# State-space output tables built in the input projections and kept in DRAM, with earlier operands for the output projection

## The chip, the cores and the metric

The kernel runs on one core of a Trainium2 chip. The core has a matrix engine (PE; its weight loads are shown apart as PEld), three engines for elementwise work (DVE, ACT, POOL), a queue engine (SP) that issues most transfers, and 16 DMA engines that carry them; ACT issues transfers too. The metric is the device time of one execution in microseconds (us); the time of a kernel is the median of its runs.

## The reference

A two-layer encoder over 1,040 rows (16 learned rows and 1,024 given ones) of width 1,024. The even layer computes one input projection that feeds two groups: attention with 8 heads, and a state-space layer; both are gated, put side by side and sent through `w_out_even`. The odd layer is an mLSTM block. The part that matters is the state-space layer, per direction:

```python
a_bar = jnp.exp(a * dt)
b_bar = ((a_bar - 1.0) / a)[..., None] * lax.complex(b_re, b_im)
bu = jnp.einsum('blgp,gnp->blgn', ug, b_bar)
_, states = lax.associative_scan(_linear_combine, (a_seq, bu), axis=1, reverse=reverse)
y = y + jnp.einsum('blgn,gpn->blgp', states, c).real.reshape(bsz, l, S5_WIDTH)
...
y = jax.nn.gelu(y)
y = y * jax.nn.sigmoid(y @ w_glu + b_glu)
```

There are 64 groups (`G`) of 16 channels (`GP`) with 64 complex states (`NS`) in each of two directions.

## The kernel before

The program is a row of stages, each a block with its own buffers; all engines meet between them: `front` (norm, input projection, rotary positions, gates; 0 to about 476 us), `s5_states`, `heads` (attention, beside the scan on POOL), `s5_outputs` (870 to 1019), `s5_glu`, `project_rows` for the even layer (from 1136), the stages of the odd layer, and `project_rows` again.

In `front` a unit is 128 output columns: 8 units of u, then keys and values, then for each head a query unit and two gate units a and b. PE runs 72 products for a unit in three column pieces into one of two PSUM regions; the region is wanted again two units later. POOL splits the weights of a later unit into a high and a low part. ACT evicts u into `staged` and stores it with one transfer a unit into `u_d`, laid out `[group, channel, s, chunk]`. DVE normalises queries (`normalise`) and multiplies gates (`gate`). DVE has also made the powers `pw_out` and the matrices `B` and `C` of the state-space layer in the middle of this stage.

A time step is written as `8 * chunk + s`: 130 chunks (`CH`) of 8 steps (`T`). `s5_states` loads u with one transfer for each s and each eight groups, 16 partitions each, builds input tables on DVE and multiplies. `s5_outputs` goes over eight turns of eight groups (`GB`). For each turn:

- DVE builds the output table in two halves (`complex_table`, six operations each: powers times `C`), and puts `B` apart by direction in `b_apart`.
- PE forms the lag matrices from table and `b_apart` (`lags(n)`: 16 products, 32 instructions, into four PSUM tiles `ends` and `zero` that hold one turn).
- DVE copies them into `kt`, of which there is one buffer, so the copies of a turn wait until the windows of the turn before are loaded.
- SP spreads `kt` to `toe` by eight transfers, one for each s (`windows(n)`), and loads u by eight (`load_u(n)`).
- ACT and POOL gather the scan's states for the turn into `rhs`.
- PE multiplies `toe` with u and the table with the states (`mix(n)`) into one of four PSUM tiles a group; ACT evicts them through the gelu, stores y with eight transfers, then gathers for the turn after the next.

The order on PE is written out by hand:

```python
lags(0)
lags(1)
for n in range(NB):
    if n + 2 < NB:
        lags(n + 2)
    mix(n)
```

`project_rows` computes its product over the first half of `cat` (the attention's part) for all rows, then over the second. Its weights are loaded row by row into `w_raw` and its input by quarters into `x_raw`; ACT copies them to the high part, POOL (weights) and DVE (input) make the low part, and PE starts when the high parts of the first weight row and the first input tile are there.

Of the kernel before, what the change touches and what calls it, by code (L numbers as in the profile page):

```python
# [18 lines left out]
D = 1024  # L19
L = 1040  # L20
META = 16
P = 128
# [80 lines left out]
def trunk(nc, a, out):  # L103
    outer = ExitStack()
    Stage.finished = []
    with outer:
# [3 lines left out]
        def dram(name, *shape, dtype=F32):  # L110
            return nc.dram_tensor(f"{name}_d", shape, dtype).ap()
        d = dict(
            res=dram("res", L, D), part=dram("part", NT, P, D), u=dram("u", G, GP, T, CH), y=dram("y", G, GP, T, CH),
# [3 lines left out]
            kt=dram("kt", MH, P, NT, MK),  # L117
            bm=dram("bm", 2, MH, L), ends=dram("ends", 2, MH, 2, NT), hh=dram("hh", 2 * KC, P, L),
# [15 lines left out]
        s5_glu(nc, a, c, d)  # L134
        with ExitStack() as with_h:
            sh = Stage(nc, with_h)
            h = [sh.sb(n, [P, KC, L], F32R) for n in ("h_hi", "h_lo")]
            project_rows(nc, a, d, c, a["w_out_even"], d["cat"], 0, ROWS, h=h)
            units, count = odd_units()
            weights = UnitWeights(nc, sh, [2 if kind in "qk" else KC for kind, _, _ in units] + [KC] * (4 * KC - 2))  # L140
            hs, sz0 = sh.sb("hs", [P, NT, MV]), sh.sb("sz0", [P, 2, L])
# [166 lines left out]
for _m in (112, 112, 128, 112, 112, 128, 112, 112, 112):  # L308
    ROWS.append((sum(n for _, n in ROWS), _m))
LAST_ROWS = [(META + i * P, P) for i in range((L - META) // P)]  # L310
# [12 lines left out]
def project_rows(nc, a, d, c, w_out, cat, layer, tiles, out=None, h=None):  # L323
# [9 lines left out]
    with stage(nc) as s:  # L333
        x = h if more else [s.sb(n, [P, HK, L], F32R) for n in ("x_hi", "x_lo")]
        w = [s.sb(n, [P, HK, D], F32R) for n in ("w_hi", "w_lo")]
        wr = s.sb("w_raw", [P, 2, D])
        xr = s.sb("x_raw", [P, HK, W])
# [7 lines left out]
        wl = [s.sem(f"w_loaded{b}") for b in range(2)]  # L345
        wh_done, wl_done, w_used = s.sem("w_hi_done"), s.sem("w_lo_done"), s.sem("w_used")
        xl = [s.sem(f"x_loaded{b}") for b in range(NQ)]
# [20 lines left out]
        with nc.Block() as block:  # L368
            @block.sync
            def _(sp):  # L370
# [322 lines left out]
def complex_table(nc, do, out, tmp, pw, x, sign, groups=GB):  # L693

    v, tt = nc.vector, nc.vector.tensor_tensor
# [9 lines left out]
    do.free(tt(tmp[:, 0], p(0), y(1), ALU.mult))  # L705
    do(tt(tmp[:, 1], p(1), y(0), ALU.mult))
    if sign > 0:
        return tt(out[:, 1], tmp[:, 0], tmp[:, 1], ALU.add)
    flat = [z.rearrange("p g s q -> p (g s q)") for z in (out[:, 1], tmp[:, 0], tmp[:, 1])]
    return v.scalar_tensor_tensor(flat[0], flat[1], -1.0, flat[2], ALU.mult, ALU.subtract)  # L710


def s5_states(nc, c, d, t):

    with stage(nc) as s:
# [13 lines left out]
        uv = d["u"].rearrange("g p s c -> s p g c")  # L729
        with nc.Block() as block:  # L730
            @block.sync
            def _(sp):
                for n in range(G // GB):
                    if n >= 2:
                        sp.wait_ge(loaded[n % 2], 16 * T * (n // 2))
                    g = slice(n * GB, (n + 1) * GB)
                    for j in range(T):
                        sp.dma_start(us[j * GP:(j + 1) * GP, g, :], uv[j][:, g, :]).then_inc(loaded[n % 2], 16)

            @block.vector  # L740
            def _(dve):
                do = Steps(dve, steps)
                do.free(nc.vector.memset(t["Z"][:, 0, :, :], 0.0))
                with do.loop(G // GB // 2, 12) as i:
                    for b in range(2):
# [4 lines left out]
                        do(complex_table(nc, do, table[:, b], tmp,  # L750
# [5 lines left out]
            def _(pe):  # L756
# [3 lines left out]
                for nb in range(G // GB):  # L760
# [11 lines left out]
                    pe.wait_ge(loaded[b], 16 * T * (nb // 2 + 1))  # L772
# [52 lines left out]
def s5_outputs(nc, c, d, t, vt):  # L825
# [6 lines left out]
    with stage(nc) as s:  # L832
# [5 lines left out]
        tmp = t["pw_in"][:, :, :, :].rearrange("p e q g -> p (e q g)").rearrange(  # L838
            "p (n h s f) -> p n h s f", n=2, h=GB // 2, s=T)
        kt = s.sb("kt", [GP, GB, K])  # L840
# [7 lines left out]
        built = s.sem("table_built")  # L848
# [6 lines left out]
        uv = d["u"].rearrange("g p s c -> s p g c")  # L855
        yv = d["y"].rearrange("g p s c -> s p g c")
        with nc.Block() as block:
            @block.sync
            def _(sp):
                def load_u(n):  # L860
                    if n >= 2:
                        sp.wait_ge(done, (n - 1) * GB)
                    for j in range(T):
# [3 lines left out]
                def windows(n):  # L867
# [3 lines left out]
                    for j in range(T):  # L871
                        off = (T - 1 - j) * GP
                        sp.dma_start(toe[j * GP:(j + 1) * GP, n % 2, :, :],
                                     kt[:, :, off:off + P]).then_inc(windowed[n % 2], 16)
                load_u(0)
                load_u(1)
                windows(0)
                windows(1)
                for n in range(2, NB):
                    load_u(n)  # L880
                    windows(n)

            @block.vector
            def _(dve):
# [3 lines left out]
                do.free(v.memset(apart[:, :, :, :, :], 0.0))  # L888
                do(v.tensor_tensor(diag[:, :, :], t["skip"][0:GP, :].unsqueeze(2).broadcast_to([GP, G, GP]),
                                   c["ident"][0:GP, 0:GP].unsqueeze(1).broadcast_to([GP, G, GP]), ALU.mult))  # L890

                def tables(n):
# [3 lines left out]
                    do.free(v.tensor_copy(apart[f, n % 2, :, :, 0:GP], t["B"][f, :, g, :]))  # L896
                    do.free(v.tensor_copy(apart[r, n % 2, :, :, 32:32 + GP], t["B"][r, :, g, :]))
                    for m in range(2):
                        if n >= 4:
                            dve.wait_ge(done, (n - 4) * GB + HALF * (m + 1))  # L900
                        half = slice(n * GB + m * HALF, n * GB + (m + 1) * HALF)
                        do(complex_table(nc, do, table[:, n % 4, :, m * HALF:(m + 1) * HALF], tmp,
# [23 lines left out]
            def _(pe):  # L926
# [37 lines left out]
                for n in range(NB):  # L964
                    if n + 2 < NB:
                        lags(n + 2)
# [2146 lines left out]
```

## Time and profile before

| | us |
|---|---|
| runs | 2755.52, 2761.51, 2766.86 |
| median | 2761.51 |
| profiled execution, its own time | 2767.62 |
| its span, first to last instruction | 2765.8 |
| PE busy in the span | 2509.6 (91%) |
| DVE, ACT, POOL busy | 1379.3 (50%), 1015.8 (37%), 1104.6 (40%) |

Busy shares are averages over stages with different limits; a stage is read by what its PE waits for. "Idle before" a group of instructions, in brackets in the order of time, names what ended the idle time.

### The profile page before, as it was taken

To read this page: it belongs to the slowest core of one execution; us is meant where nothing else is said; L and a number is where in the kernel's file an instruction comes from. 1 tells how busy PE (TensorE), PEld (TensorE's weight loads), DVE (VectorE), ACT (ScalarE), POOL (GpSimd) and SP (SyncE) were. 2 spreads that over 40 slices of the span, in tenths; PEclk is the share of its full clock that TensorE was granted. 3 is DMA by queue.
4 is the path that set the end of the run, shared out by engine and by line. 5 is a ranking of instruction groups with operands and counts; after the bars stand their busy time and mean duration, and the time that the engine had idled before them with its cause. 6 is when DMAs were issued, how large, how long until landed. Compare 5 with 4: busy or idle time off the path is not lost. (4 is left out here: it accounts for less than half of the span.)

```text
span 2765.8 us, 40593 instructions
## 1 busy us (share of the span) xinstructions
PE 2509.6 (91%) x15206; PEld 2169.5 (78%) x15206; DVE 1379.3 (50%) x2092; ACT 1015.8 (37%) x2146; POOL 1104.6 (40%) x1114
## 2 busy tenths in 40 slices
PE   6999998789996859799799999899998899999798
PEld 5988887678885658677588888777777689999687
DVE  6554334767776925414554453555555542222314
ACT  4232221766674332223223223356556420000331
POOL 3444441077674224402153553443343255554320
PEclk9999999989998879999899999999999899999899
DMA  6323332401101563445423343452533265442544
GB/s 165 109 69 108 106 101 77 66 25 48 47 31 39 102 158 118 141 156 159 118 89 127 116 155 119 135 178 93 172 126 131 84 231 174 141 140 93 184 167 152
DMA packets 272199, 328.30 MB, mean 119 GB/s; under 512 B 46068, under 2 KB 220814, under 8 KB 270870
## 3 DMA queue, kind: packets, MB, share of 16 engines
q1 hardware_dynamic: 236150, 247.62, 29.9%
q10 hardware_dynamic: 35872, 78.26, 7.6%
q8 instruction: 118, 1.93, 0.3%
q14 instruction: 59, 0.48, 0.1%
HBM read 212.75 MB, written 103.55 MB: 114 GB/s over the span
## 5 line engine op out<-in xcount | busy, mean ns | idle before, releaser
L1048 POOL TENSOR_TENSOR w_hi<-w_raw,ones 128x512 fp32r<-128x512 f32 (+1 forms) x232 | 282.1, 1216 | 775.6 <-PE r L1059 341.2
L1059 PE MATMUL r<-h_lo,w_hi 128*128 128x264 f32 (+1 forms) x1200 | 395.5, 330 | 7.4 <-PEq L2437 7.4
L1059 PE MATMUL r<-h_hi,w_lo 128*128 128x264 f32 (+1 forms) x1200 | 386.8, 322 | 0.0
L1059 PE MATMUL r<-h_hi,w_hi 128*128 128x264 f32 (+1 forms) x1200 | 386.2, 322 | 0.0
L1050 POOL TENSOR_TENSOR w_lo<-w_raw,w_hi 128x512 fp32r<-128x512 f32 (+1 forms) x232 | 343.3, 1480 | 18.2
L1059 PEld LDWEIGHTS r<-h_lo,w_hi 128*128 128x128 f32 x1200 | 226.9, 189 | 28.9 <-issue 9.9
L1059 PEld LDWEIGHTS r<-h_hi,w_hi 128*128 128x128 f32 x1200 | 227.0, 189 | 21.3 <-issue 2.4
L1059 PEld LDWEIGHTS r<-h_hi,w_lo 128*128 128x128 f32 x1200 | 226.8, 189 | 17.6
L445 POOL TENSOR_TENSOR w_lo<-w_raw,w_hi 128x512 fp32r<-128x512 f32 x64 | 86.9, 1384 | 212.2 <-ACT w_hi L521 212.0
L1749 PE MATMUL o<-v,prob 116*116 116x129 f32 (+1 forms) x1296 | 166.1, 274 | 0.3 <-ACT prob L1799 0.3
L1059 PE MATMUL x<-h_lo,w_hi 128*128 128x264 f32 (+1 forms) x432 | 156.1, 361 | 6.9 <-POOL w_lo L1050 6.9
L1749 PEld LDWEIGHTS o<-v,prob 116*116 116x116 f32 (+1 forms) x1296 | 158.3, 180 | 3.9 <-ACT prob L1799 0.5
L815 POOL TENSOR_TENSOR scan<-Z,step 128x256 f32<-128x256 f32 x130 | 96.4, 742 | 153.1 <-POOLq L186 109.0
L1059 PE MATMUL z<-h_lo,w_hi 128*128 128x264 f32 (+1 forms) x384 | 147.2, 383 | 6.8 <-PEq L186 4.7
L1059 PE MATMUL x<-h_hi,w_lo 128*128 128x264 f32 (+1 forms) x432 | 140.1, 324 | 0.0
L1059 PE MATMUL x<-h_hi,w_hi 128*128 128x264 f32 (+1 forms) x432 | 139.9, 324 | 0.0
L3042 DVE TENSOR_TENSOR buffer<-buffer 128x1040 f32<-128x1040 f32 x16 | 25.6, 1603 | 217.0 <-ACT buffer L3016 217.0
L1059 PE MATMUL z<-h_hi,w_hi 128*128 128x264 f32 (+1 forms) x384 | 128.0, 333 | 0.0
L1059 PE MATMUL z<-h_hi,w_lo 128*128 128x264 f32 (+1 forms) x384 | 127.7, 333 | 0.0
L1059 PE MATMUL r<-xc_hi,w_lo 128*128 128x264 f32 (+1 forms) x384 | 123.3, 321 | 0.0
L1059 PE MATMUL r<-xc_lo,w_hi 128*128 128x264 f32 (+1 forms) x384 | 123.2, 321 | 0.0
L1059 PE MATMUL r<-xc_hi,w_hi 128*128 128x264 f32 (+1 forms) x384 | 123.1, 321 | 0.0
(372 smaller groups left out, 6236.2 us busy)
## 6 DMA issues: line engine op xcount, KB each, us to landing
w_raw<-in_w_in_even SPq DMA_DIRECT2D x72, 256.0 KB, 2.9
w_raw<-in_w_in_odd SPq DMA_DIRECT2D x64, 256.0 KB, 3.4
w_raw<-in_w_ogate SPq DMA_DIRECT2D x64, 256.0 KB, 2.8
v_d<-vs ACTq DMA_DIRECT2D x8, 1152.0 KB, 4.2
us<-u_d SPq DMA_DIRECT2D x128, 65.0 KB, 3.2
xc_d<-xc ACTq DMA_DIRECT2D x8, 1040.0 KB, 6.5
qk_d<-qk ACTq DMA_DIRECT2D x16, 520.0 KB, 2.7
sz_d<-sz SPq DMA_DIRECT2D x8, 1040.0 KB, 6.8
```

Of the source, the lines that this page charges most:

```text
L445: nc.gpsimd.tensor_tensor(w[1][:, at % HK, cols], wr[:, at % 2, cols], w[0][:, at % HK, cols].bitcast(F32), ALU.subtract).then_inc(wl_done, 1)
L815: do(tt(tmp[:, :, :, :], now.broadcast_to([P, 2, 2, G]), t["step"][:, :, :].rearrange("p (o q) g -> p o q g", o=2), ALU.mult))
L1048: self.nc.gpsimd.tensor_tensor(hi, raw, one, ALU.mult).then_inc(self.hi_done, 1)
L1050: self.nc.gpsimd.tensor_tensor(lo, raw, hi.bitcast(F32), ALU.subtract).then_inc(self.split, 1)
L1059: ins = self.nc.tensor.matmul(bank[:, 0:n], w[:, u % self.buffers, k, :], z[:, off:off + n], start=(first and k == 0 and w is self.hi and ...
L1749: last = nc.tensor.matmul(o_slot(w)[0:m, :], sb[0:kn, n % NB, k, i * m:(i + 1) * m], vt[0:kn, k, g, :], start=(k == 0), stop=(k == NT - 1))
L3042: do(v.tensor_tensor(og[:, b, :], og[:, b, :], cz[:, b, :], ALU.mult))
```

## The change

- The output tables are built in `front`, on DVE, half a table behind each gate unit (two behind the first), in a spare buffer and in `staged`, which is free by then; SP stores them to `tab_d`. `s5_outputs` loads a whole table with one transfer; it has no table work on DVE.
- `u_d` is laid out `[s, channel, group, chunk]`. ACT stores a unit with eight transfers, one for each group. `s5_states` and `s5_outputs` load eight groups with one transfer of 128 partitions.
- `kt` has two buffers, in partitions 0 and 32. The copies of a turn wait for the windows of two turns before.
- PE forms the lags of four turns ahead of the first `mix`. Those of turns 4 to 7 stand where they stood, ahead of `mix(2)` to `mix(5)`.
- The windows of turn 0 are issued by SP (even s) and ACT (odd s). For later turns SP issues the windows first, then u, then the table of two turns ahead.
- POOL's gather waits until `b_apart` is filled for two turns.
- The first two weight rows and the first group of x of the even layer's `project_rows` are loaded into one buffer (`ahead`) at the end of `s5_glu`'s SP queue. The same buffer holds `hs` and `sz0` of the odd layer.

```diff
-            res=..., u=dram("u", G, GP, T, CH), ...
+            res=..., u=dram("u", T, GP, G, CH), ...
+            tab=dram("tab", G // GB, P, 2, 2, GB // 2 * T * GP),
...
 def front
-                            act.dma_start(uv[u], st[:, b, :, :]).then_inc(u_stored[b], 16)
+                            for g in range(GB):
+                                act.dma_start(uv[u * GB + g], st[g * GP:(g + 1) * GP, b, :, :]).then_inc(u_stored[b], 16)
...
+                    if u - 5 in gate_at:
+                        store_tables(u - 5)
...
+                def build(n):
+                    if n == 0:
+                        dve.wait_ge(v_turned, 3 * KV)
+                        dve.wait_ge(u_stored[1], 16 * GB * (KC // 2))
+                    if n >= 2:
+                        dve.wait_ge(tab_stored[n % 2], 16 * (n // 2))
+                    half = slice(n * HG, (n + 1) * HG)
+                    do(complex_table(nc.vector, do, tabs[n % 2].rearrange("p (q g s f) -> p q g s f", q=2, g=HG, s=T), ttmp,
+                                     t["pw_out"][:, :, :, half].rearrange("p s q g -> p q s g"),
+                                     t["C"][:, :, half, :], -1, HG))
+                    dve.sem_inc(tabled, 1)
...
                     if kind in "ab":
                         gate(u)
+                        for one in made_after[u]:
+                            build(one)
...
 def s5_outputs
-        kt = s.sb("kt", [GP, GB, K])
+        kt = s.sb("kt", [32 + GP, GB, K])
...
-                    for j in range(T):
-                        sp.dma_start(us[j * GP:(j + 1) * GP, n % 2, :, :],
-                                     uv[j][:, n * GB:(n + 1) * GB, :]).then_inc(u_loaded[n % 2], 16)
+                    sp.dma_start(us[:, n % 2, :, :], uv[:, n * GB:(n + 1) * GB, :]).then_inc(u_loaded[n % 2], 16)
...
+                def load_table(n):
+                    if n >= 4:
+                        sp.wait_ge(done, (n - 3) * GB)
+                    sp.dma_start(table[:, n % 4].rearrange("p q g s f -> p (q g s f)"),
+                                 d["tab"][n].rearrange("p q h x -> p (q h x)")).then_inc(tab_loaded[n % 4], 16)
...
-                        if n and m == 0:
-                            dve.wait_ge(windowed[(n - 1) % 2], 16 * T * ((n - 1) // 2 + 1))
+                        if n >= 2 and m == 0:
+                            dve.wait_ge(windowed[n % 2], 16 * T * (n // 2))
...
-                tables(0)
                 for n in range(1, NB):
-                    tables(n)
+                    if n >= 2:
+                        set_b_apart(n)
                     lags(n - 1)
...
+                        if m == 0:
+                            pe.wait_ge(set_apart, n + 1)
+                            pe.wait_ge(tab_loaded[n % 4], 16 * (n // 4 + 1))
                         if at == 0:
-                            pe.wait_ge(built, 2 * n + h + 1)
                             if n:
                                 pe.wait_ge(lag_copied, 2 * n - 1 + h)
...
-                lags(0)
-                lags(1)
+                for n in range(4):
+                    lags(n)
                 for n in range(NB):
-                    if n + 2 < NB:
+                    if n >= 2 and n + 2 < NB:
                         lags(n + 2)
                     mix(n)
...
+                act.wait_ge(lag_copied, 2)
+                for j in range(1, T, 2):
+                    off = (T - 1 - j) * GP
+                    act.dma_start(toe[j * GP:(j + 1) * GP, 0, :, :], kt[0:GP, :, off:off + P]).then_inc(windowed[0], 16)
...
 def s5_glu
+                for b in range(2):
+                    sp.dma_start(given["w"][:, b, :], w_out[b]).then_inc(given["w_loaded"][b], 16)
+                for q in range(4):
+                    k = slice(q * KC // 4, (q + 1) * KC // 4)
+                    sp.dma_start(given["x"][:, k, :], cat[:, k, 0:FIRST_COLS]).then_inc(given["x_loaded"][q], 16)
...
 def project_rows
-                load_w(0)
-                load_x(0, 0, 0)
-                load_w(1)
-                for q in range(1, NQ):
-                    load_x(0, 0, q)
+                if not given:
+                    load_w(0)
+                    load_x(0, 0, 0)
+                    load_w(1)
+                    for q in range(1, NQ):
+                        load_x(0, 0, q)
```

The SP queue from the entry of `s5_outputs` on, before the change (`us` is u, `toe` the windows; a count is of transfers in a row):

```order
L864 DMA us<-u_d 16x8x130 x16
L873 DMA toe<-kt 16x8x128 x16
L864 DMA us<-u_d 16x8x130 x8
L873 DMA toe<-kt 16x8x128 x8
L864 DMA us<-u_d 16x8x130 x8
```

And the same place of the changed kernel, where `tab` is a table:

```order
L880 DMA tab<-tab_d 128x2048
L866 DMA us<-u_d 128x1040
L880 DMA tab<-tab_d 128x2048
L866 DMA us<-u_d 128x1040
L880 DMA tab<-tab_d 128x2048 x2
L874 DMA toe<-kt 16x8x128 x20
L866 DMA us<-u_d 128x1040
L880 DMA tab<-tab_d 128x2048
L874 DMA toe<-kt 16x8x128 x8
L866 DMA us<-u_d 128x1040
L880 DMA tab<-tab_d 128x2048
```

Four tables stand ahead of the first windows; table n + 2 stands behind the windows and the u of turn n.

DVE in `front`, two gate units and the start of the next query, before the change (`work<-work,r` is a gate piece, `scratch` holds the rotary tables):

```order
L1587 TENSOR_TENSOR work<-work,r_42 128x264
L1587 TENSOR_TENSOR work<-work,r_42 128x512
L1587 TENSOR_TENSOR work<-work,r_42 128x264
L1587 TENSOR_TENSOR work<-work,r_43 128x264
L1587 TENSOR_TENSOR work<-work,r_43 128x512
L1587 TENSOR_TENSOR work<-work,r_43 128x264
L1570 TENSOR_TENSOR work<-work,scratch 128x1040
```

The same place of the changed kernel, from the last piece of the first gate unit on:

```order
L1620 TENSOR_TENSOR work<-work,r_41 128x264
L711 TENSOR_TENSOR staged<-pw_out,C 128x512
L712 TENSOR_TENSOR staged<-pw_out,C 128x512
L713 TENSOR_TENSOR table<-staged 128x512
L714 TENSOR_TENSOR staged<-pw_out,C 128x512
L715 TENSOR_TENSOR staged<-pw_out,C 128x512
L716 TENSOR_TENSOR table<-staged 128x512
L1620 TENSOR_TENSOR work<-work,r_42 128x264
L1620 TENSOR_TENSOR work<-work,r_42 128x512
L1620 TENSOR_TENSOR work<-work,r_42 128x264
L711 TENSOR_TENSOR staged<-pw_out,C 128x512
L712 TENSOR_TENSOR staged<-pw_out,C 128x512
```

Six operations stand behind the last piece of each gate unit, ahead of the next unit's gate or query.

SP at the end of `s5_glu` and the entry of `project_rows`, before the change (`gate<-gb_d` is the last load of `s5_glu`):

```order
L1937 DMA gate<-gb_d 128x1040
...
L382 DMA w_raw<-in_w_out_even 128x1024
L376 DMA x_raw<-cat_d 128x2x352
L382 DMA w_raw<-in_w_out_even 128x1024
L376 DMA x_raw<-cat_d 128x2x352 x3
L382 DMA w_raw<-in_w_out_even 128x1024 x4
```

The same place of the changed kernel, where lines 1988 and 1991 are in `s5_glu` and line 390 is in `project_rows`:

```order
L1984 DMA gate<-gb_d 128x1040
L1988 DMA ahead<-in_w_out_even 128x1024 x2
L1991 DMA ahead<-cat_d 128x2x352 x4
...
L390 DMA ahead<-in_w_out_even 128x1024 x4
```

The six first loads moved from behind the meeting of the engines to ahead of it.

## Rows read from the trace of the kernel before

**Rows 1.** Stretches: us, busy PE, PEld, DVE, ACT, POOL, clock, DMA share, GB/s

```profile
30.00:470.00 440.00, 439.63 (x2725) 393.53 (x2724) 220.59 (x250) 126.48 (x217) 176.27 (x136) 1.00 0.34 98
922.00:977.00 55.00, 50.09 (x454) 41.22 (x452) 52.24 (x80) 24.16 (x41) 16.98 (x8) 0.94 0.57 117
```

**Rows 2.** Order of time, PE in `s5_outputs`: start, length, line, what, idle before

```profile
882.91 0.29 PE L937 MATMUL lag_zero<-C,B 128*16 128x16 f32 x4 [15.53 <-DVEq L905]
...
890.63 0.26 PE L937 MATMUL lag_zero<-C,B 128*16 128x16 f32 x4
...
897.75 0.27 PE L937 MATMUL lag_zero<-C,B 128*16 128x16 f32 x4 [6.29 <-DVE kt L918]
...
917.00 0.49 PE L957 MATMUL yp<-us,toe 128*128 128x130 f32 x2
...
922.56 0.27 PE L937 MATMUL lag_zero<-C,B 128*16 128x16 f32 x4
...
928.66 0.49 PE L957 MATMUL yp<-us,toe 128*128 128x130 f32 x2
```

**Rows 3.** Order of time, DVE at the start of `s5_outputs`

```profile
870.60 1.34 DVE L888 MEMSET b_apart<- 128x1536 f32 x1 [2.91 <-PEq L1655]
...
877.12 2.29 DVE L702 TENSOR_TENSOR pw_in<-pw_out,C 128x512 f32<-128x512 f32 x1
...
883.55 0.69 DVE L703 TENSOR_TENSOR pw_in<-pw_out,C 128x512 f32<-128x512 f32 x1
...
896.23 0.62 DVE L914 COPY kt<-lags 16x448 f32<-16x448 f32 x1
...
897.63 0.62 DVE L914 COPY kt<-lags 16x448 f32<-16x448 f32 x1
```

**Rows 4.** Transfers of the whole run: count, KB each, median us to landing

```profile
toe<-kt SPq DMA_DIRECT2D x64, 64.0 KB, 2.6
...
scratch<-in_rope SPq DMA_DIRECT2D x1, 1040.0 KB, 6.4
```

**Rows 5.** Order of time, SP: issues of one turn's windows

```profile
927.09 5.53 SPq L873 DMA_DIRECT2D toe<-kt  x8
```

**Rows 6.** Order of time, ACT in `s5_outputs`: evictions and stores of y

```profile
922.67 0.28 ACT L1000 ACTIVATE v<-yp 128x130 f32<-128x130 f32 x1 [0.39 <-PE yp L959]
922.98 3.92 ACTq L1004 DMA_DIRECT2D y_d<-v  x8
...
930.82 0.57 ACT L1000 ACTIVATE v<-yp 128x130 f32<-128x130 f32 x3
...
988.91 0.28 ACT L1000 ACTIVATE v<-yp 128x130 f32<-128x130 f32 x1 [0.39 <-PE yp L959]
```

**Rows 7.** Order of time, PE in `mix(6)`, after idling

```profile
997.12 0.80 PE L957 MATMUL yp<-us,toe 128*128 128x130 f32 x2 [4.75 <-ACT v L1000]
...
998.59 0.64 PE L957 MATMUL yp<-us,toe 128*128 128x130 f32 x2
...
999.88 0.64 PE L957 MATMUL yp<-us,toe 128*128 128x130 f32 x2
```

**Rows 8.** Order of time, entry of the even `project_rows`: SP, ACT, PE

```profile
1136.77 0.34 SPq L382 DMA_DIRECT2D w_raw<-in_w_out_even  x1
...
1141.93 0.50 ACT L530 ACTIVATE h_hi<-x_raw 128x352 fp32r<-128x352 f32 x1 [10.70 <-DMA x_raw<-cat_d]
...
1143.52 2.87 PE L454 MATMUL slot<-w_hi,h_hi 128*112 128x512 f32 x6 [13.55 <-ACT w_hi L521]
```

**Rows 9.** Order of time, DVE in `front`, one cycle of three units

```profile
374.48 1.74 DVE L1570 TENSOR_TENSOR work<-work,scratch 128x1040 f32<-128x1040 f32 x1 [11.09 <-ACT work L1327]
...
387.79 1.84 DVE L1587 TENSOR_TENSOR work<-work,r 128x264 f32<-128x264 f32 x3
...
398.99 0.43 DVE L1587 TENSOR_TENSOR work<-work,r 128x264 f32<-128x264 f32 x1 [2.02 <-ACT work L1345]
...
410.50 1.74 DVE L1570 TENSOR_TENSOR work<-work,scratch 128x1040 f32<-128x1040 f32 x1 [11.09 <-ACT work L1327]
```

More of the change, by code:

```diff
@@ L320, in load_rows, with project_rows @@
     return 16
-def project_rows(nc, a, d, c, w_out, cat, layer, tiles, out=None, h=None):
+def project_rows(nc, a, d, c, w_out, cat, layer, tiles, out=None, h=None, given=None):
     HK, SL, HQ = KC, 3, 2
@@ L847, in s5_outputs @@
         u_loaded = [s.sem(f"u_loaded{b}") for b in range(2)]
-        built = s.sem("table_built")
+        tab_loaded, set_apart = [s.sem(f"table_loaded{b}") for b in range(4)], s.sem("b_set_apart")
         gathered = [s.sem(f"states_gathered{b}") for b in range(2)]
@@ L887, in _, with set_b_apart @@
                 f, r = slice(0, NS), slice(NS, P)
[L888 to L892, printed above, removed]
+                def set_b_apart(n):
                     g = slice(n * GB, (n + 1) * GB)
@@ L895, in tables @@
                         dve.wait_ge(lag, 2 * (n - 1))
[L896 to L902, printed above, removed]
-                                         t["pw_out"][:, :, :, half].rearrange("p s q g -> p q s g"),
-                                         t["C"][:, :, half, :], -1, HALF))
-                        dve.sem_inc(built, 1)
+                    v.tensor_copy(apart[f, n % 2, :, :, 0:GP], t["B"][f, :, g, :])
+                    v.tensor_copy(apart[r, n % 2, :, :, 32:32 + GP], t["B"][r, :, g, :]).then_inc(set_apart, 1)
+                do(v.memset(apart[:, :, :, :, :], 0.0))
+                set_b_apart(0)
+                set_b_apart(1)
+                do(v.tensor_tensor(diag[:, :, :], t["skip"][0:GP, :].unsqueeze(2).broadcast_to([GP, G, GP]),
+                                   c["ident"][0:GP, 0:GP].unsqueeze(1).broadcast_to([GP, G, GP]), ALU.mult))
                 def lags(n):
@@ L1099, in front @@
     ready = (3, 7, 9)
+    HG = GB // 2
+    NX = 2 * G // GB
+    made_after = {u: [] for u in gates}
+    for n in range(NX):
+        made_after[gates[max(n - 1, 0)]].append(n)
     def made_at(u, p):
@@ L1187, in _, with store_tables @@
                 load_given(sp, a, dict(a=a_in, d=d_rows, log_dt=logdt, loaded=params))
-                for u in range(2, len(units) + 4):
+                def store_tables(u):
+                    for n in made_after[u]:
+                        sp.wait_ge(tabled, n + 1)
+                        sp.dma_start(d["tab"][n // 2, :, :, n % 2, :], tabs[n % 2].rearrange("p (q x) -> p q x", q=2)).then_inc(tab_stored[n % 2], 16)
+                for u in range(2, len(units) + 5):
                     if u < len(units):
```

96 lines of the change are left out of this document (56 added, 40 removed).

## The prediction

> **What bounds the kernel now.** I read the busy time by stretch first, then the order of time on each engine where TensorE (PE) waits. From 30 to 470 us, the input projections of `front`, PE is busy 439.63 of 440 us while DVE has 220.59 and POOL 176.27 [rows 1]: PE sets the pace there and DVE, ACT and POOL have room. In `s5_outputs` it is otherwise. In a stretch of 55 us of its steady turns DVE is busy 52.24 us [rows 1], because it builds two half tables for each turn (a turn is one `n`: eight groups). PE's first lag product starts at 882.91, after 15.53 us of waiting for DVE's table, and the first `mix` at 917.00 [rows 2]. From there the last eviction of turn 0 (922.67) to that of turn 5 (988.91) is 66.2 us, 13.2 a turn [rows 6], where PE alone needs 6.10 us of lags (922.56 to 928.66) and 5.56 of mix (917.00 to 922.56), 11.7 together [rows 2]. The third place is the entry of `project_rows` for the even layer: its first transfer is issued at 1136.77, the first operand is used at 1141.93, and PE's first product stands at 1143.52, 13.55 us idle [rows 8].
>
> **The change, part by part.**
>
> *Start of `s5_outputs`.* Before, DVE starts at 870.60 with the memset, then copies, then six operations for a half table [rows 3]. Now six operations per half table are gone from here; PE's first lags need the table by transfer and `apart`. Four `apart` copies and a 1.34 us memset are done well before a transfer lands. One table is 128 rows of 8 KB, 1,024 KB. No such load is in the trace; the nearest is the `in_rope` load, 1,040 KB of the same shape, 6.4 us from issue to landing [rows 4]. So table 0 is there at 870.60 + 6.4 = 877.0, and lags 0 starts 5.9 us earlier than 882.91. Lags 0 ran from 882.91 to about 891.4 (the eighth group begins at 890.63 and takes 0.76, a warm group by 6.10 / 8) [rows 2]: 8.5 us with slow first groups, and I keep that. Before, lags 1 then waited 6.29 us for DVE's copies, which stood behind the next tables [rows 2]. A half's copies take 1.40 us (896.23 to 897.63) [rows 3], less than half a lags pass, 3.05, so with no tables in DVE's queue lags 1 to 3 follow without a gap: 877.0 + 8.5 + 3 x 6.1 = 903.8 is the first mix, against 917.00. That is **13.2 us**, and one more lags pass is behind it than before.
>
> What must be there by 903.8 is late by nothing I can see: windows 0 can be issued when both halves of lags 0 are copied, 885.5 + 1.4 = 886.9; four transfers each on SP and ACT at 5.53 / 8 = 0.69 us [rows 5] and 2.6 us to land [rows 4] give 892. The split over two queues would save 2.8 us of issue, but lags 1 to 3 hide it: worth nothing. The second lag buffer matters here: with it DVE copies lags 1 before windows 0 have landed. Bounds: if the other five loads issued behind table 0 share its bandwidth, it can be as late as all 5.1 MB. Nothing prices that in this stretch; 4 us late takes 4 from the 13.2. If it lands like a 2.6 us small transfer, 3.8 more is gained.
>
> *The turns.* I count from the end of mix 0, E. ACT's order is as before: its eight y transfers begin at 922.98 and the next eviction only comes at 930.82, after the gather [rows 6], which is E + 8.3. Mix 1 now follows mix 0 at once, so PE fills four PSUM tiles and idles from E + 2.8 to E + 8.6. After 4.75 us of such idling the next groups ran 1.29 us apart (998.59 to 999.88) [rows 7], not 0.69; four of them end mix 1 at E + 13.8. Table 4 is issued when mix 0 is done, behind eight windows (5.53 us) and one u load: E + 6.3, landing at E + 12.7. Lags 4 to E + 19.9, mix 2 to E + 25.5. From now on every table is issued 6.3 us after the mix two before it and lands 6.4 us later: table 5 at 13.8 + 12.7 = 26.5 (a stall of 1.0), so mix 3 ends at 38.2; table 6 at 38.2; mix 4 ends at 49.9; table 7 at 50.9 (stall 1.0); mix 5 ends at 62.6. Against 66.2 that is **3.6 us**. The tail from mix 5 is the same in both. The beat thus goes from DVE to PE, with ACT and the table transfer close behind: that is why removing 52 busy us of 55 from DVE gives little here. Bounds: no stall for a table saves 2.0 more; a table landing 4.2 us later in each of four turns costs up to 16.8.
>
> *Projection's operands.* Two weight rows and the first group of x are loaded at the end of `s5_glu`'s queue, one unit before its end. ACT can then start where SP issued its first load: 1141.93 - 1136.77 = **5.1 us** [rows 8]. PE's first product moves with it, since its wait is for ACT's `w_hi`; the chain behind it (POOL's low part, weight row 2) hangs on ACT and moves too. Between nothing, if weight row 2 holds PE up, and 6.
>
> *Hidden work.* In `front`, 16 half tables of six DVE operations, 16 stores on SP, and u stored by eight ACT issues instead of one. A half table is 6 x 0.69 = 4.2 us [rows 3]. A cycle of three units is 36.0 us (374.48 to 410.50); DVE's normalising ends at 387.79, the last gate piece starts at 398.99, and DVE idles to 410.50 [rows 9]. One build fits after the first gate, one in the 11 us after the second. The gates' PSUM is wanted two units later. Cost nothing; uncovered it would be 16 x 4.2 = 67 us. Eight ACT issues are 3.9 us by the y stores (922.98 to the gather behind it, 930.82 less two gathers of about 2) [rows 6]; a u unit lasts over 11 us and ACT is busy 126 of 440 [rows 1]: nothing. Fewer u loads in `s5_states` move nothing, since DVE's tables set that stage.
>
> **Sum.** 13.2 + 3.6 + 5.1 = 21.9 us. The profiled execution took 2767.6 us (span 2765.8), 6 above the median of 2761.5; taken from the median this gives **2740**.
>
> **Rivals.**
>
> *Slow tables.* If 1 MB beside y, windows and u lands in 10.6 instead of 6.4 us, the start loses 4.2 and the four turns up to 16.8: 21.9 - 21.0 leaves 1, so 2761. For it: DMA is already busy 0.57 in the turns [rows 1] and a table adds 1 MB to each. Against: the new u load is one transfer of long rows in place of eight of 520 B runs, and three lags passes cover the start. Half of it, 2750, is more likely than all.
>
> *No stall at all.* Tables land in 5 us, and ACT's gap in mix 1 costs no slow groups: 3.6 becomes 8, so 2735.
>
> *Slower: DVE's builds hold PE in `front`.* POOL splits weights there, and a DVE operation issued while POOL copied took 2.29 us instead of 0.69 [rows 3]. If all six did, a build is 13.7 us; two with 16.8 us of other DVE work in a cycle make 44 of 36.0, so eight cycles lose 8 us each: 2740 + 64 = 2804, less what the two units of slack take. It decides from a build of (36.0 - 16.8) / 2 = 9.6 us. Against: 2.29 is the wait for one POOL copy of 2 us, and POOL is busy only 176 of 440 us [rows 1]; with all of a unit's POOL work (176 / 440 x 12 = 4.8 us) ahead of it a build is 9.0, still under 9.6.
>
> The Trainium skill, "SBUF — State Buffer", section "Who interferes with whom", states that a DVE instruction with two SBUF inputs contends with a GpSimd instruction that reads SBUF, and that the one to issue second is blocked until the first is done. By that rule the build would be the 9.0 us just worked out; the 2.29 us row agrees with it, and it is the reason that this rival has a chance at all.
>
> *Only part of it happens.* The turns stay at 13.2 because ACT takes DVE's place: 21.9 - 3.6 = 18.3, 2743. Inside my range.
>
> **How the numbers follow.** Forecast (with the last rival) 0.60; no stall 0.17; slow tables, half to all of it, 0.19; builds in the way 0.04. About 0.5% (14 us) is what a measurement of this kernel tells from no change; the three runs lie 11 us apart. Below 2747.7 lie the forecast, no stall and a part of the slow tables: faster 0.82. Within 0.5%: the rest of the slow tables and run to run scatter, 0.14. Slower 0.04. The range goes from no stall with a fast run, 2735 - 6 = 2729, to half the slow tables with a slow one, 2753.
>
> **What would show it.** First mix about 33 us after the stage's start instead of 47; ACT's last eviction of turn 5 about 62 us after that of turn 0; lags 5 and 7 waiting a microsecond for `tab`; PE idle about 6 us inside mix 1; PE's first projection product 5 us earlier after the last of `s5_glu`; no new PE idle in `front`. The prediction is wrong if `tab` lands late enough to stall every lags pass, if ACT's issues grow with DMA traffic, or if DVE's normalising slips behind the builds.

## The result, and the profile after

The changed kernel takes 2751.8 us (median of 6 runs, 2747.45 to 2753.0) where the kernel before took 2760.69 (six runs beside it): a ratio of 0.9968, interval 0.9953 to 0.9983, so 4.7 to 13 us faster, 8.9 by the medians. One of the six runs of the kernel before took 3652.64 us, which nothing on record explains; without it their median is 2759.86 and the gain 8.1 us. The 2751.8 us is inside the forecast range, but of the 21.9 us forecast it has 8.9. The profiled execution took 2747.45 us, its span is 2745.6.

I read the trace in the order of the prediction. By stretches (us, busy PE, PEld, DVE, ACT, POOL, clock, DMA share, GB/s), to set beside [rows 1]:

```profile
30.00:470.00 440.00, 438.95 (x2729) 392.59 (x2727) 315.60 (x347) 126.54 (x219) 190.69 (x136) 1.00 0.42 117
922.00:977.00 55.00, 46.18 (x421) 38.00 (x420) 11.95 (x28) 21.29 (x36) 14.88 (x8) 0.97 0.73 174
```

`front` is as full on PE as before, with 95 us more on DVE. In the turns of `s5_outputs` DVE has fallen from 52.24 to 11.95 of 55 us, as forecast, and PE has not risen: it fell from 50.09 to 46.18. So something else ends the waits. The order of time on PE there, which answers to [rows 2]:

```profile
873.19 0.27 PE L945 MATMUL lag_zero<-C,B 128*16 128x16 f32 x4 [7.76 <-DMA tab<-tab_d]
...
899.94 0.49 PE L965 MATMUL yp<-us,toe 128*128 128x130 f32 x2
...
916.66 0.80 PE L965 MATMUL yp<-us,toe 128*128 128x130 f32 x2 [8.40 <-ACT v L1009]
...
932.51 0.49 PE L965 MATMUL yp<-us,toe 128*128 128x130 f32 x2 [2.14 <-ACT v L1009]
...
946.63 0.49 PE L965 MATMUL yp<-us,toe 128*128 128x130 f32 x2 [1.98 <-ACT v L1009]
...
962.66 0.49 PE L965 MATMUL yp<-us,toe 128*128 128x130 f32 x2 [2.47 <-ACT v L1009]
```

`lag_zero` and `lags` are the lag products, `yp` is `mix`. The start came as forecast. DVE's first step is now at 868.64:

```profile
868.64 1.34 DVE L907 MEMSET b_apart<- 128x1536 f32 x1 [2.90 <-PEq L1702]
```

So the first `mix` (899.94) stands 31.3 us behind it and not 46.4 [rows 2, 3]. After that every long idle time of PE ends with an eviction of ACT, 8.40 us in turn 1, about 2 in each of turns 2 to 5, 8.32 in turn 6 and 2.81 in turn 7. ACT, which answers to [rows 6]:

```profile
905.61 0.28 ACT L1009 ACTIVATE v<-yp 128x130 f32<-128x130 f32 x1 [0.39 <-PE yp L967]
905.92 6.68 ACTq L1013 DMA_DIRECT2D y_d<-v  x8
912.65 3.80 ACT L997 ACTIVATE rhs<-Z 64x1040 f32<-64x1040 f32 x2 [6.76 <-issue]
916.35 0.74 ACT L1009 ACTIVATE v<-yp 128x130 f32<-128x130 f32 x4
...
979.65 0.28 ACT L1009 ACTIVATE v<-yp 128x130 f32<-128x130 f32 x1 [0.39 <-PE yp L967]
...
1006.04 0.28 ACT L1009 ACTIVATE v<-yp 128x130 f32<-128x130 f32 x1 [0.88 <-PE yp L967]
```

The eight y issues take 6.68 us, not 3.92, and the gap between the last eviction of a turn and the next eviction is 10.74 us, not 8.15. From the last eviction of turn 0 to that of turn 5 are 979.65 - 905.61 = 74.0 us; before they were 66.2, and 62.6 were forecast. The last eviction of the stage is 26.4 us behind that of turn 5 (1006.04); before it was 24.0 us behind (988.91 [rows 6] to this row):

```profile
1012.92 0.28 ACT L1000 ACTIVATE v<-yp 128x130 f32<-128x130 f32 x1 [0.39 <-PE yp L959]
```

What stands beside these issues is on SP, which answers to [rows 5]:

```profile
905.66 6.84 SPq L874 DMA_DIRECT2D toe<-kt  x8
912.54 0.65 SPq L866 DMA_DIRECT2D us<-u_d  x1
913.23 0.54 SPq L880 DMA_DIRECT2D tab<-tab_d  x1
```

Before, SP issued u first (eight issues from 922.66) and the windows at 927.09, when ACT's y issues were over. Now the windows stand at the head of SP's turn, in the same 6.8 us as the y issues. The table itself is not late: its median landing is 7.1 us, and no wait for `tab` follows the first. The entry of `project_rows`, which answers to [rows 8] (ACT, then PE):

```profile
1128.86 0.50 ACT L539 ACTIVATE h_hi<-ahead 128x352 fp32r<-128x352 f32 x1 [4.71 <-PEq L1972]
```

```profile
1130.45 2.87 PE L463 MATMUL slot<-w_hi,h_hi 128*112 128x512 f32 x6 [7.55 <-ACT w_hi L530]
```

PE is idle 7.55 us here, 6.0 less than before. Set against each other, the two traces give, in us (minus is faster):

| stretch | forecast | measured |
|---|---|---|
| start of `s5_outputs` to first `mix` | -13.2 | -15.1 |
| last eviction of turn 0 to that of turn 5 | -3.6 | +7.8 |
| from there to the last eviction (24.0 before, 26.4 after) | 0 | +2.4 |
| entry of `project_rows`, PE's idle time | -5.1 | -6.0 |
| its first groups, to the first `part` copy | 0 | -1.1 |
| `s5_states` to the first step of `heads` | 0 | -1.6 |
| `front`, `heads`, `s5_glu` | 0 | -0.5 |

The sum is -14.1, up to the first after-norm step of the even layer. Behind it the code is the same, and yet 6.1 us more are saved there in this pair of executions (1487.25 to 1481.19). Over the nine runs below, all of which have the changed kernel's code there, that stretch took from 1480.9 to 1488.3 us, so this part is scatter. The turns scatter too: 74.0 here, 73.6, 76.7 and 78.4 in runs 8, 7 and 5 below, whose turns are the same. The profiled pair, 20.2 us apart by its spans, is thus not a measure of the gain; the medians, 8.9 us apart, are.

### The profile page after: what moved, and what is told of

Same layout as the page of the kernel before. It is cut to its first block and busy times, and to the rows that moved or that the text cites. A ratio compares the mean times of both kernels' runs of the same rounds, so it can differ in the third digit from the quotient of the medians.

```text
span 2745.6 us, 40558 instructions
## 1 busy us (share of the span) xinstructions
PE 2499.9 (91%) x15206; PEld 2163.2 (79%) x15206; DVE 1398.2 (51%) x2092; ACT 1013.5 (37%) x2146; POOL 1135.4 (41%) x1114
## 5 line engine op out<-in xcount | busy, mean ns | idle before, releaser
L1061 POOL TENSOR_TENSOR w_hi<-w_raw,ones 128x512 fp32r<-128x512 f32 (+1 forms) x232 | 289.5, 1248 | 757.7 <-PE r L1072 325.7
L1063 POOL TENSOR_TENSOR w_lo<-w_raw,w_hi 128x512 fp32r<-128x512 f32 (+1 forms) x232 | 350.3, 1510 | 18.2
L3096 DVE TENSOR_TENSOR buffer<-buffer 128x1040 f32<-128x1040 f32 x16 | 25.7, 1604 | 216.5 <-ACT buffer L3070 216.5
L3070 ACT ACTIVATE buffer<-r,cols_a 128x264 f32<-128x264 f32 (+1 forms) x42 | 23.1, 550 | 269.8 <-PE r L1072 265.3
```

Source lines behind the costliest of these rows:

```text
L1061: self.nc.gpsimd.tensor_tensor(hi, raw, one, ALU.mult).then_inc(self.hi_done, 1)
L1063: self.nc.gpsimd.tensor_tensor(lo, raw, hi.bitcast(F32), ALU.subtract).then_inc(self.split, 1)
L3070: nc.scalar.activation(og[:, o % 2, off:off + m], src, ACT.Sigmoid, bias=c["col"]("b_ogate", o)).then_inc(read, 1)
L3096: do(v.tensor_tensor(og[:, b, :], og[:, b, :], cz[:, b, :], ALU.mult))
```

## The experiments

Theory: the window transfers that now run beside ACT's y issues make these longer, and ACT's gap with them sets the beat of the turns. Rival: the added traffic of 1 MB tables does it. All edits are made in the changed kernel, and a time is set against its 2751.8 us as a difference of medians. "..." in an edit or a row stands for lines left out. A run's "turns 0 to 5" go from the last eviction of turn 0 to that of turn 5.

**1. No windows from turn 2 on.**

```
                 for n in range(2, NB):
-                    windows(n)
                     load_u(n)
...
```

The waits of DVE and PE for these windows go with them.

> Leaves out: in the state-space outputs the window transfers of turns 2 to 7 (their products use the windows of turns 0 and 1). In the changed kernel ACT's eight y issues of a turn took 6.6 to 7.0 us, beside eight window issues on SP, where they took 3.9 before. Theory A (the window transfers, from one on-chip buffer to the other, hold up the y issues beside them): without them a turn's y issues are back at 3.7 to 4.1 us, ACT's gap from last eviction to next eviction falls from 10.7 to about 8, PE's idle of 2.0 to 2.5 us inside the turns goes, and the last evictions of turns 0 and 5 lie about 62 us apart instead of 74.0. Theory B (the 1 MB tables and the one-piece u loads are what slows the y issues): y issues stay at about 6.7 us in the turns that load a table, and the distance stays at 70 or more.

```profile
904.46 0.28 ACT L1008 ACTIVATE v<-yp 128x130 f32<-128x130 f32 x1 [0.39 <-PE yp L966]
904.77 4.39 ACTq L1012 DMA_DIRECT2D y_d<-v  x8
...
930.57 4.13 ACTq L1012 DMA_DIRECT2D y_d<-v  x8
...
965.24 0.28 ACT L1008 ACTIVATE v<-yp 128x130 f32<-128x130 f32 x1 [0.39 <-PE yp L966]
```

These are ACT's rows. The y issues of these turns are back at 3.89 to 4.39 us, and turns 0 to 5 take 965.24 - 904.46 = 60.8 us, with only one wait of PE left in them (6.11 us in turn 1). One run: 2731.5 us. The rest of my model of the turns stands with this: with y issues of the length that I had carried over it said 62.6, and 60.6 without its two stalls for a table, of which this trace shows none.

**2. Eight window issues, an eighth of the bytes.**

```
+                    g = GB if n < 2 else 1
-                        sp.dma_start(toe[j * GP:(j + 1) * GP, n % 2, :, :], kt[..., :, off:off + P])
+                        sp.dma_start(toe[j * GP:(j + 1) * GP, n % 2, 0:g, :], kt[..., 0:g, off:off + P])
```

> Leaves out: seven of the eight groups of each window transfer of turns 2 to 7; SP still issues eight transfers per turn, each of an eighth of the bytes. If the windows slow the y issues by the number of issues that stand on the other queue (theory A1), y issues stay at 6.6 to 7.0 us and the turns at 74 us from turn 0 to 5. If they do it by their traffic (theory A2), y issues fall to about 4 us and the turns to about 62. Theory B (tables and u loads) says no change.

```profile
904.52 4.85 ACTq L1014 DMA_DIRECT2D y_d<-v  x8
...
944.47 6.05 ACTq L1014 DMA_DIRECT2D y_d<-v  x8
```

Neither version of the theory is right by itself: the y issues of turns 0 to 5 take 4.8 to 6.05 us, between those without windows and those with whole ones, and turns 0 to 5 take 65.7 us (one run, 2740.4). With an eighth of the bytes a part of the lengthening goes and a part stays, so the bytes alone do not set it, nor does the number of transfers.

**3. No tables from turn 4 on.**

```
-                    if n + 2 < NB:
-                        load_table(n + 2)
...
```

PE's wait for these tables goes with them.

> Leaves out: the loads of tables 4 to 7 (lag products and outputs of those turns use tables 0 to 3). Theory A (windows): nothing changes in the y issues, 6.6 to 7.0 us, and turns 0 to 5 stay within 2 us of 74. Theory B (tables' traffic): y issues fall to about 4 us in turns 1 to 4, and turns 0 to 5 take about 62 us. The rival of my prediction that tables land late and stall the lag products would show here as an idle time that goes; I expect none, since the changed kernel shows no wait for a table after the first.

```profile
906.04 6.60 ACTq L1011 DMA_DIRECT2D y_d<-v  x8
...
966.13 7.48 ACTq L1011 DMA_DIRECT2D y_d<-v  x8
...
982.31 0.28 ACT L1007 ACTIVATE v<-yp 128x130 f32<-128x130 f32 x1 [1.02 <-PE yp L965]
```

Without the tables' traffic the y issues are as long (6.3 to 7.5 us) and turns 0 to 5 take 76.6 us, inside the 73.6 to 78.4 of turns with tables (one run, 2754.9). The rival falls, and with it my own rival of slow tables: no cost of their transfers shows in the turns.

**4. y issued by SP.**

```
...
                 for n in range(2, NB):
-                    windows(n)
-                    load_u(n)
                     if n + 2 < NB:
                         load_table(n + 2)
+                    windows(n)
+                    load_u(n)
+                    store_y(n - 2)
+                for n in range(NB - 2, NB):
+                    store_y(n)
...
-                    for j in range(T):
-                        act.dma_start(yv[j][:, n * GB:(n + 1) * GB, :],
-                                      ys[j * GP:(j + 1) * GP, b, :, :]).then_inc(y_stored[b], 16)
...
```

`store_y(n)` waits for the evictions of turn n and issues its eight y transfers.

> The changed kernel with the y transfers issued by SP, behind the table, windows and u of the same turn, so that between two turns ACT has only its gather of 3.8 us. If ACT's gap sets the beat of the turns (theory A), PE no longer waits for an eviction: a turn is lags 6.1 plus mix 5.6 = 11.7 us, turns 0 to 5 take about 59 us instead of 74.0, the two last mixes follow each other at once and end 11 to 13 us after turn 5 instead of 26.4; the kernel is 25 to 30 us faster than the changed one, about 2724 us. If SP's queue becomes the bound (18 issues of 0.46 to 0.85 us, 8.3 to 15 us a turn), windows or y come late, turns of 13 to 15 us, about 2745.

Four runs: 2723.15 us, ratio to before 0.9869 (0.9852 to 0.9885), which is 28.7 us faster than the changed kernel (27 by the two ratios to the kernel before). ACT's evictions, then SP's issues of the second of these turns:

```profile
904.62 0.28 ACT L1020 ACTIVATE v<-yp 128x130 f32<-128x130 f32 x1 [0.39 <-PE yp L978]
...
958.51 0.28 ACT L1020 ACTIVATE v<-yp 128x130 f32<-128x130 f32 x1 [0.39 <-PE yp L978]
...
970.81 0.45 ACT L1020 ACTIVATE v<-yp 128x130 f32<-128x130 f32 x2 [4.76 <-DMA y_d<-v]
...
975.79 0.28 ACT L1020 ACTIVATE v<-yp 128x130 f32<-128x130 f32 x1 [0.39 <-PE yp L978]
```

```profile
915.54 0.44 SPq L880 DMA_DIRECT2D tab<-tab_d  x1
916.09 5.33 SPq L874 DMA_DIRECT2D toe<-kt  x8
921.46 0.69 SPq L866 DMA_DIRECT2D us<-u_d  x1
922.19 5.09 SPq L893 DMA_DIRECT2D y_d<-v  x8
```

Turns 0 to 5 take 53.9 us, 11.66 a turn but for the first, which has no lags in it (7.25): I had put 59, because I counted lags in all five. The same 18 issues fit in SP's turn of 11.7 us. The end is 4 to 6 us longer than I put it: the last mix and evictions wait for the u and y transfers of SP's full queue (17.3 us from turn 5's last eviction, where I had 11 to 13). The total came out as expected because these two misses cancel; that is luck.

**5. The projection's operands late again.**

```
-                if not given:
-                    load_w(0)
-                    ...
+                load_w(0)
+                load_x(0, 0, 0)
+                load_w(1)
...
-                    sp.dma_start(given["w"][:, b, :], w_out[b]).then_inc(given["w_loaded"][b], 16)
...
```

> The changed kernel with the projection's first weight rows and x loaded again at the start of the projection itself, everything else as changed. My prediction's term: ACT's first step falls back by 5.1 us (6.0 us by the two traces, where PE's idle before its first product went from 13.55 to 7.55), and about 1 us more in the groups after it, since PE has idled longer: 5 to 7 us slower than the changed kernel's 2751.8, so 2757 to 2759, and PE idle 13 to 14 us before the first product. Rival: weight row 2 holds PE up later and gives the gain back: 2752, with the idle time after the first products larger in the changed kernel.

```profile
1140.31 2.87 PE L462 MATMUL slot<-w_hi,h_hi 128*112 128x512 f32 x6 [12.10 <-ACT w_hi L529]
```

Eleven runs: 2756.9 us, ratio to before 0.9986 (0.9977 to 0.9995). So the part on the outputs alone is worth 1.4 to 6.3 us of the 16.8 forecast, and the operands are worth the difference, about 5 us. PE's idle time falls from 12.10 to 7.55 by them, 4.55 us, where 13 to 14 were expected in this run: the step holds in place and nearly in size. (The other 1.45 us of the 6.0 do not hang on the operands but on what else changed at that boundary; no run separates them.) The 1 us more that I expected in the groups behind is not there: from PE's first product to the first `part` copy it is 33.1 us here, 33.0 in the changed kernel and 34.1 before. So that microsecond does not hang on the operands either.

**6. Windows after y, with nothing left out.**

```
                     if n >= 2:
                         sp.wait_ge(done, (n - 1) * GB)
+                        sp.wait_ge(y_stored[n % 2], 16 * T * (n // 2))
...
-                    windows(n)
-                    load_u(n)
                     if n + 2 < NB:
                         load_table(n + 2)
+                    load_u(n)
+                    windows(n)
```

> The changed kernel with SP's eight windows of a turn issued only when the y transfers of two turns before, whose buffer they go by, have landed, and with the table and u of the turn ahead of them. Nothing is left out, and the two sets of eight issues are no longer side by side. Theory A (windows beside the y issues are what makes these take 6.7 us): y issues 3.9 to 4.4 us, turns 0 to 5 in 60 to 62 us instead of 74.0, so about 12 to 14 us faster than the changed kernel, 2738 to 2740. If ACT's issues are slow for another reason: y issues 6 us or more, 74 us, 2752. If the late windows hold up the mixes: PE waits for window transfers in turns 2 to 7, 2745 or more.

```profile
914.77 5.12 SPq L875 DMA_DIRECT2D toe<-kt  x8
...
944.71 6.88 SPq L875 DMA_DIRECT2D toe<-kt  x8
```

```profile
905.46 4.52 ACTq L1014 DMA_DIRECT2D y_d<-v  x8
...
945.58 6.75 ACTq L1014 DMA_DIRECT2D y_d<-v  x8
```

Five runs: 2742.14 us, ratio 0.9935 (0.9922 to 0.9949), 9.7 us faster than the changed kernel; turns 0 to 5 take 68.7 us, not the 60 to 62 expected, because the beat moved and y of turn 3 met the windows of turn 4 again. That is the clearest pair, in one execution: apart, eight windows take 5.12 us to issue and eight y 4.52; side by side 6.88 and 6.75. PE also waits for windows, 1.5 and 2.5 us in turns 3 and 4, 5.6 and 4.0 in turns 6 and 7, so the later windows take back a part of the gain.

**7. Each half table of `front` built twice.**

```
-                    do(complex_table(nc.vector, do, tabs[n % 2]...
+                    for _ in range(2):
+                        do(complex_table(nc.vector, do, tabs[n % 2]...
```

> The changed kernel with each of the 16 half tables in the input projections built twice over, so that the cover of my prediction's hidden work is priced. A build takes 5.9 to 6.9 us in the changed kernel's trace (4.2 in my prediction), beside 16.8 us of other DVE work in a cycle of 36.0; two builds done twice make 16.8 + 4 x 6.4 = 42.4. By the point that the prediction gave for the rival (a build of 9.6 us; here 12.8), PE must wait 6.4 us a cycle: about 50 us in eight cycles, less the slack of two units, so 25 to 50 us slower than the changed kernel, 2777 to 2802. If DVE's work has more cover than that (the gates' results may wait), no change: 2752, with PE at no idle time in that stretch.

First the changed kernel's DVE in `front`, a build behind a gate's pieces [rows 9]:

```profile
388.70 0.69 DVE L711 TENSOR_TENSOR staged<-pw_out,C 128x512 f32<-128x512 f32 x1
389.31 1.53 DVE L712 TENSOR_TENSOR staged<-pw_out,C 128x512 f32<-128x512 f32 x1
390.88 1.67 DVE L713 TENSOR_TENSOR table<-staged 128x512 f32<-128x512 f32 x1
392.58 0.69 DVE L714 TENSOR_TENSOR staged<-pw_out,C 128x512 f32<-128x512 f32 x1
393.19 0.69 DVE L715 TENSOR_TENSOR staged<-pw_out,C 128x512 f32<-128x512 f32 x1
393.91 0.69 DVE L716 TENSOR_TENSOR table<-staged 128x512 f32<-128x512 f32 x1
```

POOL was splitting weights beside the two long operations:

```profile
388.77 1.52 POOL L1061 TENSOR_TENSOR w_hi<-w_raw,ones 128x512 fp32r<-128x512 f32 x1
390.37 1.63 POOL L1063 TENSOR_TENSOR w_lo<-w_raw,w_hi 128x512 fp32r<-128x512 f32 x1
```

Then the experiment's stretches (two with the columns of [rows 1]), and its largest PE group in `front` with the idle time before it:

```profile
180.00:240.00 60.00, 51.46 (x322) 46.29 (x321) 48.09 (x43) 13.92 (x27) 31.30 (x20) 0.94 0.22 69
240.00:300.00 60.00, 60.00 (x356) 53.08 (x356) 57.36 (x56) 16.27 (x27) 22.95 (x16) 0.97 0.44 135
```

```profile
L1072 PE MATMUL r<-h_lo,w_hi 128*128 128x264 f32 (+1 forms) x818 | 272.5, 333 | 15.0 <-DVEq L1621 14.9
```

A build takes 5.9 us here and 6.9 in the next unit, not 4.2 (4.1 to 7.7 over the sixteen), and still costs nothing: PE is busy 60.00 of every 60 us from 60 to 420 in the changed kernel. Built twice over they cost 25.7 us by the medians (four runs, 2777.5 us, ratio to before 1.0053, 1.0037 to 1.0069; about 23 by the two ratios), at the low end of the 25 to 50 expected. PE waits 14.9 us in all for DVE there, 8.5 of them in the first of the two stretches, and the stage ends behind DVE's last doubled build and gate, 26.7 us later (the next stage's first DVE step is at 503.26, for 476.53). The cover is real, and does not reach for twice the work.

**8. The first windows all on SP.**

```
-                windows(0, range(0, T, 2))
+                windows(0)
...
-                act.wait_ge(lag_copied, 2)
-                for j in range(1, T, 2):
...
-                    act.dma_start(toe[j * GP:(j + 1) * GP, 0, :, :], ...
```

> The changed kernel with all eight windows of turn 0 issued by SP, none by ACT. My prediction gave the split over two queues nothing, since lags 1 to 3 hide it: first mix again 31 to 33 us after the stage's first issue, no wait for a window, same time (2748 to 2755). Rival: it carries the early start: first mix 2 to 3 us later.

```profile
901.15 0.28 ACT L1009 ACTIVATE v<-yp 128x130 f32<-128x130 f32 x1 [23.73 <-PE yp L967]
```

SP's first issue is at 868.52, so the first eviction comes 32.6 us behind it, as in the changed kernel (868.24 to 900.92, 32.7). One run, 2749.9 us. The split over two queues is worth nothing, as forecast.

**9. Windows issued by POOL.**

```
-                    windows(n)
...
+                        for j in range(T):
+                            gp.dma_start(toe[j * GP:(j + 1) * GP, n % 2, :, :], kt[...]).then_inc(win2[n % 2], 16)
...
```

> The changed kernel with the window transfers of turns 2 to 7 issued by POOL, ahead of its copies for the same turn, in place of SP; nothing is left out. It asks whether the y issues on ACT are slow because of the windows' traffic or because the windows are issued on the queue beside them. If it is the traffic: y issues stay at 5.5 to 7 us and turns 0 to 5 at about 70 to 74 us. If it is SP's issuing: y issues fall to 3.9 to 4.5 us, as without windows (3.89 to 4.39), and turns 0 to 5 to 60 to 62 us, unless POOL, whose issue times no run here has shown, takes more than the 11.7 us of a turn for its eight windows and copies (4 us): then PE waits for windows, and the turns are longer than 74.

```profile
938.52 4.17 POOL L987 DMA_DIRECT2D toe<-kt  x8 [11.58 <-PE yp L967]
```

```profile
918.91 9.77 ACTq L1018 DMA_DIRECT2D y_d<-v  x8
...
938.57 6.94 ACTq L1018 DMA_DIRECT2D y_d<-v  x8
```

Ten runs: 2758.43 us, ratio to before 0.999 (0.9976 to 1.0004); turns 0 to 5 take 80.8 us, longer than the 70 to 74 expected. SP issues nothing beside them but a u and a table, POOL's eight issues take 4.17 us, and ACT's y issues take 5.0 us in turn 0 and 6.4 to 9.8 in turns 1 to 5. In turn 0 POOL's issues stood beside the y issues too, but only 15 packets of the windows moved in that time (904.8 to 909.8); in turn 1, the longest, 250 moved (918.9 to 928.7). So the y issues are held up by the windows' transfers, whichever queue issues them. The Trainium skill, "DMA: Bandwidth & Descriptors", section "Issuing engines are not separate DMA queues", says that transfers begun from different engines run on the same 16 DMA engines, and that spreading them saves only the issuing time, which is usually small beside the transfer itself. This run agrees with the first half, since windows begun by POOL lengthen ACT's issues as SP's did. For one transfer the second half agrees as well, 0.69 us of issue against 3.3 us to landing (medians of the changed kernel's 64 y transfers). But eight issues in a row are 6.7 of ACT's gap of 10.7 us, and run 4 shows what it is worth to take them out of it.

## Why the prediction was wrong

*Bounds.* That PE bounds `front`, DVE the turns and the idle entry the projection was right: `front` stayed full, and the other two moved when their part was changed.

*Start, 13.2 us: right, 15.1.* Table 0 was used 5.0 us after its issue (868.24 to 873.19), not 6.4, and from there to the first `mix` it took 26.75 us where the prediction had 8.5 + 18.3 = 26.8. So the 1.9 us above the forecast are the table's earlier landing. The split did what was said, nothing (run 8); the second lag buffer was not tested by itself, but the lag products of turns 0 to 3 follow without a gap.

*Turns, 3.6 us: wrong, a loss of 7.8.* The step that failed is "ACT's order is as before: its eight y transfers begin at 922.98 and the next eviction only comes at 930.82": I carried an issue time of 3.92 us into a place where it has another neighbour. Before, SP's windows came behind eight u issues, when y was issued [rows 5, 6]. The diff puts `windows(n)` first. The prediction saw this, as it has table 4 issued "behind eight windows (5.53 us)", but it priced the windows for the table alone and not for the y issues beside them. What it named as a sign of being wrong, "if ACT's issues grow with DMA traffic", is what came. ACT's gap is 10.74 and not 8.15 us. In turn 1 PE idles 8.40 where about 6 was forecast. In the turns after it PE has 6.1 us of lags and 2.8 of free PSUM tiles, 8.9 in all, to cover the gap: the forecast's 8.3 fitted under it by 0.6, the real gap does not, so PE waits about 2 us in these turns, and in turns 1 and 3 some groups behind the wait run 1.3 us apart where others run 0.67. Runs 1, 4 and 6 show it: take the windows away from the y issues, or the y issues from ACT, and the turns go to 60.8 and 53.9; take them apart in part, and they go to 68.7.

*Tail, "the same": wrong by 2.4 us,* from the same cause: y of turn 5 takes 6.60 us to issue (3.85 before). Without windows (run 1) it takes 3.89 and the tail 22.2 us.

*Stalls of lags 5 and 7 on a table:* not there. PE waits for no table behind the first, neither in the changed kernel's turns of 14 to 16 us nor in those of 11.7 us of runs 1 and 4. Those two have no windows ahead of the table on SP, so whether a table would stall turns of 11.7 us in the changed kernel's order is not shown.

*Projection, 5.1 us: right;* it is 4.55 by run 5. The 6.0 of the table has 1.45 more from the boundary, and the 1.1 in the groups behind has another cause than the operands, which is not known.

*Hidden work: right in effect, wrong in size.* A build is 5.9 to 6.9 us in most units. The two long operations in the first build's rows stand beside two of POOL's (388.77 and 390.37), and are what the rival of the slower side named: DVE held up by POOL. The Trainium skill, "SBUF — State Buffer", section "Who interferes with whom", states it for DVE instructions with two SBUF inputs, and these rows agree (1.53 and 1.67 us for 0.69). The build did not reach the 9.6 us at which the rival would have cost time, and run 7 bears this point out: in its later cycles the doubled builds take 10.0 and 11.3 us and a cycle 37.6 us (from 340.10 to 377.66) in place of 36.0, so DVE's other work and waits are 16.3 us and the point is (36.0 - 16.3) / 2 = 9.9 us.

In sum, 11.4 us of the shortfall are in the turns and 2.4 in the tail; 1.9, 0.9, 1.1, 1.6 and 0.5 came back from the start, the projection's entry, its first groups, `s5_states` and small things: -21.9 + 13.8 - 6.0 = -14.1, the table's sum. The medians show 8.9 with an interval of 4.7 to 13; why they show less than 14.1 is not shown, but the unchanged stretch and the turns scatter by as much.

What stays open is why the windows' transfers lengthen other issues. Eight u issues beside eight y issues left these at 3.92 us [rows 6], and 1 MB tables with one u load at 3.9 to 4.4 (run 1). How full the DMA engines are does not explain it: their share was 73% beside the u loads before (922.9 to 927.0), 88% beside a table in run 1 (904.8 to 909.2, 4.39 us) and 72% beside the windows in the changed kernel (906.0 to 912.6, 6.68 us). Nor is it the bytes alone (run 2).

## What to carry to other kernels

An engine that issues transfers pays for them in its own time, and that time depends on what else is in flight; when a change moves transfers to another place in a queue, look at which issues on the other engines they will now stand beside, and whether such a pair was ever side by side in the trace. When one bound is removed, work out the gap of the next engine against its cover to a tenth of a microsecond: here 8.3 against 8.9 decided the turns. Where an engine between two matmul passes both evicts and issues, move the issues to a queue that nobody waits for: that was worth 28.7 us here by the medians, three times the change itself.

## What the runs showed of the hardware that was not expected

- Eight y issues on ACT took 3.7 us alone (turn 7), 3.8 to 4.0 beside eight u loads (4.6 in the one turn where windows began a microsecond before their end), 3.9 to 4.4 beside one u load with or without a table, 4.8 to 6.05 beside eighth-sized windows, 6.1 to 7.9 beside whole windows from SP, 5.0 to 9.8 beside windows from POOL.
- Those of turn 6 took 4.35 to 5.35 us in every run that issues y on ACT, mostly with nothing issued beside them. In the kernel before (1002.6 to 1007.9), the changed one (996.2 to 1001.0) and run 1 (979.4 to 984.0) one transfer of the instruction queue falls into this time; whether it is the cause was not tested.
- One u transfer of 520 KB costs 0.3 to 0.7 us of issue time, where eight of 65 KB took 3.7 to 4.3.
- 1 MB in 128 rows was in use 5.0 us after its issue at the start of the stage, and landed in 7.1 us by the median of eight (4.8 to 12.5).
